# Conformer convolution moved between the input projections, half of the modulation moved into the attention, first modulation weights read in two long transfers

## The edit

The convolution is worked off in steps between the projections of later token groups, with five blocks of 410 tokens, one u4 buffer and a ring of three GLU buffers in place of uT. Projections rotate over three PSUM banks in place of four, transposes over one, and the attention's scores over two pairs of banks in place of three. The first 2048 modulation columns come in two transfers (rows of 8 KB), and the projection weights are asked for right behind them. The other 16 blocks are computed at every seventh attention step. The square root and VectorE's reciprocal in the norm and the LayerNorm are replaced by a power on GpSimd, the sigmoid by a tanh (with the factor one half in the convolution's diagonal matrices), and the bias tables are cut from 13 to 7 tiles a head and exponentiated after the last group. The output projection's and the first MLP weights are asked for during the attention.

```diff
 GMAX = 4
 FF_BLOCKS = [(0, 410), (410, 410), (820, 410), (1230, 410), (1640, 408)]
-NTAB = 13
+NTAB = 7
 GROUPS = [(0, 2), (2, 4), (6, 4), (10, 4), (14, 3), (17, 2)]
-GATES = (8, 9, 10, 11, 20, 21, 22, 23)
-CN = 512
-CBLOCKS = [(2048, 16)] + [(b * CN, CN) for b in range(4)]
+MODS = (8, 9, 10, 11, 20, 21, 22, 23) + tuple(range(12, 20))
+NGATE = 8
...
-
-        def tick():
-            return later.pop(0) if later else []
-
-        out += tick()
-        for ch in range(4):
-            out += [("k", g, ch)] + tick()
-        if nq_of(g):
-            for ch in range(4):
-                out += [("q", g, ch)] + tick()
-            out += [("u", g, ch) for ch in range(4)]
-        for j in range(ntl):
-            out += [("v", t0 + j)] + tick()
-        while later:
-            out += tick()
-    out += [("kc", ch) for ch in range(4)] + [("vc", t) for t in range(2)]
-    out += mods + [("modB",)] + etab
-    for b in range(5):
-        out += [("conv", b, c) for c in range(4)] + [("convln", b)]
+            prep += [[("turn", i)] + [("norm", x) for x in nxt[j + 1:j + 2]]]
+        if g == len(GROUPS):
+            steps = [("kc", ch) for ch in range(4)] + [("vc", t) for t in range(2)]
+        else:
+            t0, ntl = GROUPS[g]
+            steps = [("k", g, ch) for ch in range(4)]
+            if nq_of(g):
+                steps += [("q", g, ch) for ch in range(4)] + [("u", g, ch) for ch in range(4)]
+            steps += [("v", t0 + j) for j in range(ntl)]
+        if g == len(GROUPS):
+            out += [("eload", h) for h in range(8)]
+        every = max(1, (len(steps) - 1) // max(1, len(prep)))
+        for k, step in enumerate(steps):
+            if prep and k % every == 0:
+                out += prep.pop(0)
+            out += [step]
+            if g < len(GROUPS) or not (conv and conv[0] and conv[0][0] == "convt"):
+                out += [x for x in conv[:1] if x]
+                conv = conv[1:]
+            if g == len(GROUPS):
+                out += [("eexp", 2 * k + i) for i in range(2) if k < 4]
+            if step == ("u", 0, 3):
+                out += [("w4",)]
+            if step[:1] == ("u",) and step[2] == 3:
+                for b in [b for b in range(NCB) if group_before(b) == g]:
+                    if ("convs", b - 1) in conv:
+                        conv.insert(conv.index(("convs", b - 1)), ("uload", b))
+                    else:
+                        conv = [("uload", b)] + conv + [None] * max(0, 4 - len(conv))
+                    conv += [("conv", b, c) for c in range(4)] + [("convs", b)] + [("convt", b, c) for c in range(4)]
+        for p in prep:
+            out += p
+    out += [x for x in conv if x]
+    out += [("modload", 0), ("modload", 1)]
+    mods = [("mod", k) for k in range(len(MODS))] + [("modB",)]
     out += [("qprep", 0), ("qprep", 1), ("qk", 0), ("qk", 1)]
     for n in range(NQ * 8):
...
+            out += [("wload",)]
+        if 48 <= n < 80:
+            out += [("wscale", n - 48)]
+        if n == 84:
+            out += [("load", 0)]
     out += pv_steps(NQ * 8 - 1) + [("yfin", NQ - 1)]
-    out += [("load", 0), ("oh",), ("n2a", 0)]
+    assert not mods
+    out += [("oh",), ("n2a", 0)]
     for t in range(NOWN):
         out += [("op", t), ("n2a", t + 1)]
...
 def keys_of(qt):
+
     kts = list(range(max(0, qt - 2), max(qt + 2, 3) + 1))
-    return kts, len(kts), 0 if qt == 0 else (4 if qt == 1 else 8)
+    tabs = [(0, 2, 2), (2, 5, 2)] if qt == 0 else [(0, 1, 3), (3, 5, 1)] if qt == 1 else [(0, 0, 5)]
...
-        v_w4, v_cvb, v_ln, v_ws, v_qb, v_q0, v_pb, v_rec, v_on, v_yT = [
-            sem("v_" + n) for n in ("w4", "cvb", "ln", "ws", "qb", "q0", "pb", "rec", "on", "yT")]
+        v_init, v_mod, v_A1, v_A2, v_gt, v_xn, v_hm, v_h, v_k, v_u, v_kc, v_vc = [
+            sem("v_" + n) for n in ("init", "mod", "A1", "A2", "gt", "xn", "hm", "h", "k", "u", "kc", "vc")]
+        v_w4, v_ln, v_ws, v_qb, v_q0, v_pb, v_rec, v_on, v_yT = [
+            sem("v_" + n) for n in ("w4", "ln", "ws", "qb", "q0", "pb", "rec", "on", "yT")]
         v_h20, v_xh, v_xm, v_rst2, v_hm2, v_h2, v_ds = [sem("v_" + n) for n in ("h20", "xh", "xm", "rst2", "hm2", "h2", "ds")]
         v_g1, v_gl, v_vl, v_dn, v_fin = [sem("v_" + n) for n in ("g1", "gl", "vl", "dn", "fin")]
-        g_qb, g_va, g_hid, g_ms3, g_rst3 = [sem("g_" + n) for n in ("qb", "va", "hid", "ms3", "rst3")]
+        g_ms, g_rst, g_ve, g_rsd, g_qb, g_va, g_hid, g_ms3, g_rst3 = [
+            sem("g_" + n) for n in ("ms", "rst", "ve", "rsd", "qb", "va", "hid", "ms3", "rst3")]
 
         ORDER = schedule()
         NTH = {}
@@ -382,16 +412,27 @@
         for step in ORDER:
             if step[0] == "u":
                 USES += [("gate",) + step[1:], step]
+            elif step[0] == "convs":
+                USES += [("s1",) + step[1:], ("s2",) + step[1:]]
             elif step[0] in ("k", "q", "v", "kc", "vc"):
                 USES.append(step)
-        EMPTIED = {"k": v_k, "q": a_q, "gate": a_sg, "u": v_u, "v": a_v, "kc": v_kc, "vc": v_vc}
+
+        def emptied(use):
+            if use[0] == "gate":
+                return a_sg, NTH[("u",) + use[1:]]
+            if use[0] in ("s1", "s2"):
+                return v_ln, LN * use[1] + (1 if use[0] == "s1" else 3)
+            return {"k": v_k, "q": a_q, "u": v_u, "v": a_v, "kc": v_kc, "vc": v_vc}[use[0]], NTH[use]
 
         def proj_bank(use):
             n = USES.index(use)
-            if n < 4:
-                return PS[1 + n % 4], None, 0
-            old = USES[n - 4]
-            return PS[1 + n % 4], EMPTIED[old[0]], NTH[old if old[0] != "gate" else ("u",) + old[1:]]
+            return (PS[1 + n % 3],) + (emptied(USES[n - 3]) if n >= 3 else (None, 0))
+
+        CBANK = (0, 4, 5, 7)
...
 
             return p_v, NTH[("v", GROUPS[g][0] + GROUPS[g][1] - 1)]
 
-        def u4_landed(b):
-            return 256 * (b // 2 + 1)
-
         def qk_banks(n):
...
+                if kind == "modS":
                     q.wait_ge(a_c, 1)
-                    q.wait_ge(d_wm[blk % 2], 16 * (blk // 2 + 1))
-                    if blk >= 8:
-                        q.wait_ge(v_A1, 1)
-                    for sub in range(2):
-                        ch = blk * 2 + sub
+                    for bank, ks in ((0, range(0, 6)), (5, range(6, 8))):
+                        q.wait_ge(d_ws[bank // 5], 16)
+                        for ch in range(16):
+                            for kc in ks:
+                                mm = T.matmul(PS[bank][:, ch * 2:ch * 2 + 2], wmS[:, kc, ch * 128:(ch + 1) * 128], ccb[:, kc, :],
+                                              start=(kc == ks[0]), stop=(kc == ks[-1]))
+                    mm.then_inc(p_ms, 1)
+                elif kind == "mod":
+                    k = step[1]
+                    w = wm[k % 2]
+                    q.wait_ge(d_wm[k % 2], 16 * (k // 2 + 1))
+                    if k < NGATE:
+                        q.wait_ge(a_cr, 1)
+                        q.wait_ge(v_gt, k)
                         for kc in range(8):
-                            mm = T.matmul(PS[0][:, ch * 2:ch * 2 + 2], w[:, kc, sub * 128:(sub + 1) * 128],
-                                          ccb[:, kc, :], start=(kc == 0), stop=(kc == 7))
-                    if blk in GATES:
-                        q.wait_ge(a_cr, 1)
-                        q.wait_ge(v_gt, GATES.index(blk))
-                        for kc in range(8):
-                            row = T.matmul(PS[5][:, 0:256], crep[:, kc, :], w[:, kc, :], start=(kc == 0), stop=(kc == 7))
-                        row.then_inc(p_row, 1)
-                    mm.then_inc(p_mod, 1)
+                            mm = T.matmul(PS[7][:, 0:256], crep[:, kc, :], w[:, kc, :], start=(kc == 0), stop=(kc == 7))
+                        mm.then_inc(p_row, 1)
+                    else:
+                        q.wait_ge(v_gt, NGATE)
+                        for sub in range(2):
+                            col = 2 * ((k - NGATE) * 2 + sub)
+                            for kc in range(8):
+                                mm = T.matmul(PS[7][:, col:col + 2], w[:, kc, sub * 128:(sub + 1) * 128], ccb[:, kc, :],
+                                              start=(kc == 0), stop=(kc == 7))
+                        mm.then_inc(p_mod, 1)
                 elif kind == "turn":
                     i = step[1]
                     q.wait_ge(d_id, 16)
                     q.wait_ge(v_xn, i + 1)
-                    q.wait_ge(v_hm, i - 1)
-                    tps = PS[6 + i % 2].bitcast(BF16)
+                    q.wait_ge(v_hm, i)
+                    tps = PS[6].bitcast(BF16)
                     for kc in range(8):
                         mm = T.transpose(tps[:, kc * 128:(kc + 1) * 128], xn[i % 2][:, kc * 128:(kc + 1) * 128], ident[:])
...
                 elif kind == "vc":
-                    t, h = step[1], h_buf(6)
...
                     b = step[1]
                     n = CBLOCKS[b][1]
```

(247 more changed lines are left out.)

212 lines of the change are left out of this document (89 added, 123 removed).

## What the kernel has to compute

```python
mod = (silu(c) @ w_mod + b_mod)[:, None, :]            # (B, 1, 6D), D = 1024
sh1, sc1, gt1, sh2, sc2, gt2 = split(mod, 6)
h  = rms_norm(x, g_norm1) * (1 + sc1) + sh1            # hc: the same for 256 context tokens
q, k, v, a, g = split(h @ w_in)                        # 512 columns each; k_c, v_c from hc
y_na = neighbourhood_attention(q, k, v, k_c, v_c)      # 8 heads of 64, window 8 x 16 plus all context keys,
                                                       # learned relative bias, one softmax
u = a * sigmoid(g)                                     # GLU
u = depthwise_conv(u, conv_w, conv_b)                  # width 31 over tokens
y_cv = silu(layer_norm(u, ln_g, ln_b))                 # over the 512 channels
x = x + gt1 * (concat([y_na, y_cv]) @ w_out)
h2 = rms_norm(x, g_norm2) * (1 + sc2) + sh2
g, v = split(depthwise_conv(h2 @ w_up, ffn_w, ffn_b))  # width 3, 2 x 2816 columns
x = x + gt2 * ((silu(g) * v) @ w_down)
out = rms_norm(x, g_final)
```

## The kernel as it stood

| | us |
|---|---|
| timed runs, median (lowest to highest) | 1152.04 (1127.41 to 1246.25) |
| profiled execution, its own time | 1125.09 |
| span of its slowest core (the eight: 1113.7 to 1123.8) | 1123.8 |

### Its profile

The page is one execution under the profiler, slowest core; times in us unless marked ns, Lnnn a source line. Parts: engine busy times, 40 slices in busy tenths (PEclk is TensorE's granted clock), DMA queues, the critical chain, the costliest instruction groups (busy, mean ns, idle before and its releaser), DMA issues.

```text
span 1123.8 us, 20260 instructions; the slowest of 8 cores (1113.7 to 1123.8 us)
## 1 busy us (share of the span) xinstructions
PE 889.0 (79%) x6980; PEld 503.1 (45%) x6980; DVE 697.8 (62%) x1054; ACT 592.8 (53%) x931; POOL 325.8 (29%) x339
## 2 busy tenths in 40 slices
PE   0142988997726545868789899999999999999994
PEld 0132644544413114767635455555555555555541
DVE  3141434343334567897739968787686686686776
ACT  2010356446513547878856575555555555555673
POOL 1300111000000030000000066566565565465674
PEclk9995999999968677999999899999999999999997
DMA  8999759323138240000094150510601502400123
GB/s 142 123 192 149 137 100 193 76 80 99 32 79 193 53 76 1 2 2 3 3 215 132 57 85 1 90 24 12 103 1 23 91 1 28 86 2 1 57 94 150
DMA packets 68261, 83.98 MB, mean 75 GB/s; under 512 B 6721, under 2 KB 55105, under 8 KB 68162
## 3 DMA queue, kind: packets, MB, share of 16 engines
q0 software_dynamic: 47136, 44.09, 25.6%
q1 hardware_dynamic: 21026, 38.60, 11.3%
HBM read 102.52 MB, written 8.39 MB: 99 GB/s over the span
## 4 chain that ended last, share of the span: by engine, by line
PE 54%; DVE 12%; DMA 11%; ACT 10%; issue 10%; SPq 2%; POOL 1%; DVEq 0%; ACTq 0%; POOLq 0%
PE psbig L606 12%; PE psbig L613 12%; PE psbig L627 12%; PE psbig L426 10%; DMA sb_wm<-w_mod 6%; PE psbig L574 3%; ACT sb_pT L691 3%; DVE sb_pT L865 2%; DMA sb_bst<-btab 2%; SPq L1051 2%; DMA sb_win<-w_in 2%; DVE sb_xm L936 1%; DMA sb_xt<-x 1%; PE psbig L504 1%; DVE sb_wout L885 1%
## 5 line engine op out<-in xcount | busy, mean ns | idle before, releaser
L1005 POOL TENSOR_TENSOR sb_vl<-sb_vl,sb_v 128x410 f32<-128x410 f32 (+1 forms) x110 | 120.8, 1098 | 242.1 <-DVE sb_vl L930 241.7
L627 PE MATMUL psbig<-sb_wdn,sb_hid 128*128 128x512 bf16 x704 | 167.5, 383 | 9.8 <-POOL sb_hid L1012 8.9
L606 PE MATMUL psbig<-sb_h2T,sb_wupg 128*128 128x412 bf16 (+1 forms) x880 | 172.2, 339 | 1.3 <-DVE sb_gl L927 1.2
L613 PE MATMUL psbig<-sb_h2T,sb_wupv 128*128 128x412 bf16 (+1 forms) x880 | 171.1, 337 | 0.0
L426 PE MATMUL psbig<-sb_hT,sb_win 128*128 128x512 bf16 (+2 forms) x704 | 138.5, 355 | 14.5 <-DMA sb_win<-w_in 11.4
L1012 POOL TENSOR_TENSOR sb_hid<-sb_sl,sb_vl 128x410 bf16<-128x410 f32 (+1 forms) x110 | 133.0, 1209 | 23.4 <-POOL sb_vl L1005 23.1
L726 ACT ACTIVATE sb_gl<-psbig,sb_fcb,sb_fcw 128x410 f32<-128x410 f32 (+1 forms) x110 | 75.9, 690 | 100.2 <-PE psbig L606 100.1
L606 PEld LDWEIGHTS psbig<-sb_h2T,sb_wupg 128*128 128x128 bf16 x880 | 86.2, 98 | 76.1 <-issue 3.8
L936 DVE TENSOR_TENSOR sb_xm<-psbig,sb_xm 128x1024 f32<-128x1024 f32 x96 | 116.0, 1215 | 6.6 <-PE psbig L627 6.4
L691 ACT ACTIVATE sb_pT<-psbig 128x896 bf16<-128x896 f32 (+1 forms) x136 | 111.3, 919 | 15.0 <-PE psbig L534 15.0
L613 PEld LDWEIGHTS psbig<-sb_h2T,sb_wupv 128*128 128x128 bf16 x880 | 86.0, 98 | 67.2 <-issue 0.2
(11 more groups left out here) (132 smaller groups left out, 1220.7 us busy)
## 6 DMA issues: line engine op xcount, KB each, us to landing
sb_wm<-w_mod POOLq DMA_DIRECT2D x24, 512.0 KB, 7.7
sb_xt<-x SPq DMA_DIRECT2D x19, 512.0 KB, 7.5
sb_xr<-x SPq DMA_DIRECT2D x16, 512.0 KB, 4.0
out<-sb_xm SPq DMA_DIRECT2D x16, 512.0 KB, 2.7
sb_u4b<-sb_uT SPq DMA_DIRECT2D x32, 135.0 KB, 3.0
sb_u4a<-sb_uT SPq DMA_DIRECT2D x32, 135.0 KB, 3.2
sb_wupg<-w_up POOLq DMA_DIRECT2D x4, 1024.0 KB, 11.1
sb_wupv<-w_up POOLq DMA_DIRECT2D x4, 1024.0 KB, 15.2
```

Of the source, the lines that this page charges most:

```text
L606: mm = T.matmul(PS[bg][:, 0:no + 2], wupg[s][:, kc, i * 128:(i + 1) * 128], h2T[:, kc, o0:o0 + no + 2], start=(kc == 0), stop=(kc == 7))
L613: mm = T.matmul(PS[bg + 1][:, 0:no + 2], wupv[s][:, kc, i * 128:(i + 1) * 128], h2T[:, kc, o0:o0 + no + 2], start=(kc == 0), stop=(kc == 7))
L627: mm = T.matmul(PS[b0 + half][:, :], hid[:, i, t * 128:(t + 1) * 128], wdn[s][:, i, half * 512:(half + 1) * 512], start=(i == 0), stop=(i ...
L1005: G.tensor_tensor(vl[k][:, 0:no], vl[k][:, 0:no], v2[k][:, 0:no], ALU.add).then_inc(g_va, 1)
```

## Expected

Before attention, the serial convolution chain of transfers, matmuls and LayerNorm was the bound, not PE; attention had little room. 1125 - 100 gained before attention + 30 given back in it = 1055, stated as 1060 us; range 1028 to 1100 us.

## Measured

Run time went up by 23.8%.

The change made the kernel slower: 1397.6 us (median of four runs, 1395.27 to 1423.49) against 1140.91 us for the kernel before, a ratio of 1.238 with a 95% interval of 1.233 to 1.242. The profiled execution's spans lie between 1387.5 and 1394.2 us on the eight cores, so all cores pay alike.

The account below looks back on a forecast made before the run.

Parts of the forecast that it names:

- a tail for the bias tables and the last LayerNorm steps: Ahead of the attention: 20 us after the projections, before the attention begins near 330 us.
- its way to a slower kernel: Attention steps in turn 55 us, modulation another 32 us, only 50 us won before attention: 1162 us; slower given 0.03.
- The end of the first group: First projection group: earlier weights and no modulation wait end it about 20 us sooner, near 88 us.
- the wait for a modulation block: Start of the kernel before: first projection group waits 30 us for a modulation block in the weights' queue.
- The stretch from there to the attention: First group's end near 88 us to attention near 330 us: PE work, stalls and tail; 100 us gained ahead of attention.
- 209 us of PE's work: Before attention: about 150 us of projections, 14 us of transposes, some 45 us of convolution and channel sums.
- the term for the stalls: Between first group and attention: 15 us of PE stalls, from three projection banks and one u4 buffer.
- 18 us of modulation matmuls: In the attention: eight gate products, 0.9 us each at full clock, and eight blocks of small matmuls add some 18 us.
- 7 us for modulation blocks late behind other weights: In the attention: modulation blocks queued behind 4 MB of other weights add some 7 us.
- 5 us for two pairs of score banks in place of three: In the attention: two score buffers instead of three add about 5 us.
- The rival of scores and exponentials in strict turn: In the attention: two score buffers force turns, 0.4 us more on 136 steps, 55 us; no chance of its own.
- The rest: MLP and output projection: stay as they are, so the sum is made in the first 580 us.

## Review

### Why the prediction was wrong

The forecast was 1060 us, 6% to 7% faster than the kernel before; the kernel took 1397.6 us, 24% more than before (ratio 1.238).

**The main cause is one operation.** The change moved the inverse root of the convolution's LayerNorm from a square root on ScalarE and a reciprocal on VectorE to a power on GpSimd, over 410 elements in each of 128 partitions. Each power took 65.8 us, and five took 329.2 us of GpSimd's time. With the power made a multiply of the same shape in the same place (which leaves out the inverse root) the kernel took 1086 us instead of 1398. With the square root and reciprocal back it took 1107 us. With the power alone put into the kernel before, that went from 1131 to 1446 us.

**The step that failed: the change of operation was left out of the sum.** The forecast priced transfers, matmuls, stalls and a tail for the bias tables and the last LayerNorm steps, and gave stalls and tail 35 us together. The two new GpSimd instructions a block had no term, and its way to a slower kernel (scores and exponentials in turn, modulation, stalls: 1162 us) did not name them either. The trace before has a power of this form, but only over one element, beside it a multiply-and-add over one element, and a multiply over 410 elements (x count | busy us, mean ns):

```profile
L1005 POOL TENSOR_TENSOR sb_vl<-sb_vl,sb_v 128x410 f32<-128x410 f32 x88 | 96.9, 1101 | 212.4 <-DVE sb_vl L930 212.1 <-issue 0.2
...
L951 POOL TENSOR_TENSOR sb_rst<-sb_rst,sb_mhalf 128x1 f32<-128x1 f32 x16 | 8.8, 549 | 2.4
...
L949 POOL TENSOR_SCALAR sb_rst<-sb_ssq 128x1 f32<-128x1 f32 x16 | 3.8, 236 | 10.3 <-ACT sb_sq L739 9.3
```

The power takes 549 ns and its neighbour 236 ns. The difference of 0.31 us could have been a fixed cost or the price of an element. Taken as the price of an element and multiplied by 5 x 410 elements it gives an estimate of about 640 us for the risk; measured were 0.16 us an element and 329 us. The 1.1 us of the multiply are 60 times too low for a power of that size.

**Why it was not hidden.** The change puts the rest of the LayerNorm some steps behind the power, which would hide a few microseconds. But each engine works in the order of one list. VectorE stood still for up to 67.5 us, at the LayerNorm, which needs the power, or at the scaling of the next tile, whose norm stood behind the power in GpSimd's queue. PE in turn stood five times for 63 to 70 us, 326 us in all, for VectorE and ScalarE to scale a tile, to empty its banks or to make the queries ready. Five powers cost 324 us more than five multiplies, and the attention starts 312 us later than with the multiply (at 676.0 us of the span against 363.8 us), so 12 us were hidden.

**The end of the first group came out right, by luck.** The forecast had the first projection group end near 88 us, about 20 us sooner. It ends at 88.7 us, but before the change it had ended at 124.1 us and not near 108, so the gain is 35 us. (The 30 us that the forecast took for the wait for a modulation block are a transfer's length in the chain of waits; PE was idle for 23.1 us of them.) The group's last matmuls, v of its two tiles, before and then after (start us, us):

```profile
122.19 1.89 PE L426 MATMUL psbig<-sb_win,sb_hT 128*128 128x512 bf16 x8
```

```profile
85.13 3.62 PE L464 MATMUL psbig<-sb_win,sb_hT 128*128 128x512 bf16 x16
```

The first projections begin at 48 us in place of 69, and a gap of 7 us remains in the group, where the weights for gates and values had not landed.

**The stretch from there to the attention wins, but less than said: the stalls were mis-sized too.** The forecast had the attention start near 330 us. With the power made a multiply it starts at 363.8 us, against 430.4 us before: 67 us sooner rather than 100. Of these about 35 us are the earlier end of the first group and 32 us the stretch behind it, which holds the interleaving but also fewer table exponentials and no modulation; no run separates these. The forecast gave the stretch 209 us of PE's work, 15 us of stalls and 20 us of tail. With the multiply it has 203 us of work, 57.5 us in which PE stands, and a tail of 13.4 us, so the term for the stalls is the one that is off, by 42 us. PE stands 17.1 us for VectorE to empty a bank of k, 16.2 us for scaled tiles, 14.0 us for ScalarE to empty a bank of q, and 7.8 us for the shifted layout's transfers. With square root and reciprocal the attention starts at 385.8 us, only 45 us ahead of before; the 22 us between the two are table loads of 1.28 us, square roots, reciprocals of 2.7 us and what waits for them. Part of the chain of waits between 200 and 330 us, with the power made a multiply, tells where to look for the stalls (start us, us, what):

```profile
...
212.63 5.82 DMA sb_xt<-x
...
254.29 2.11 SPq L1108
...
262.19 5.95 DMA sb_xt<-x
...
```

SyncE issues 16 transfers a block for the shifted layout, and the loads of the next token tiles stand behind them in its queue; line 1108, which issues the 16, makes up 23% of that stretch of the chain and the tile loads 12%. That this order makes the 57.5 us was read from the chain and not tested.

**The attention gave back about what was forecast.** It took 157.6 us in place of 132.3, 25.3 us more where 30 had been said. The forecast had 18 us of modulation matmuls, 7 us for modulation blocks late behind other weights, and 5 us for two pairs of score banks in place of three. The 64 matmuls of the gates took 8.7 us and the 128 small ones 4.3 us, 13.0 us together. PE waited for a late block only twice (start us, us, in brackets the wait):

```profile
710.78 1.41 PE L486 MATMUL psbig<-sb_wm,sb_crep 128*128 128x256 bf16 x8 [2.69 <-DMA sb_wm<-w_mod]
...
800.72 0.56 PE L493 MATMUL psbig<-sb_ccb,sb_wm 128*128 128x2 bf16 x16 [4.05 <-DMA sb_wm<-w_mod]
```

These are the loads issued right behind the output projection's and the first MLP weights in GpSimd's queue. The chain of waits shows them with 17.09 and 22.57 us, but PE worked on for most of that time and was idle for 6.7 us of it. That leaves 5.6 us, if these costs add up, for the score banks and all else, among it a granted clock of 0.92 in this stage in place of 0.97. The share of the banks alone was not separated by a run. The rival of scores and exponentials in strict turn, 55 us, did not come about. (The forecast's 1.07 us a step, which its sum does not use, was too high: the stage before took 132.3 us for 136 steps, 0.97 us each.)

**The rest** (output projection and MLP) was held to stay and did: 561.1 us before and 560.6 us after.
